# Down weights of the expert loop issued by ScalarE on its own DMA queue

### What does this kernel compute?

```python
def moe(x, router_w, router_bias, w_gate, w_up, w_down, sw_gate, sw_up, sw_down):
    ...
    def expert_block(args):
        b_tok, b_w, e = args
        xb = xt[b_tok]
        h = jax.nn.silu(xb @ w_gate[e]) * (xb @ w_up[e])
        return (h @ w_down[e]) * b_w[:, None].astype(xt.dtype)
    ...
    routed = jax.ops.segment_sum(y_rows.reshape(rows, d), row_tok, num_segments=t)
    shared = (jax.nn.silu(xt @ sw_gate) * (xt @ sw_up)) @ sw_down
    return (routed + shared).reshape(bsz, s, d)
```

### Which lines change?

SyncE issues gate and up alone in the loop. The down loads are issued by ScalarE, behind its copy of the upper half of y, and go to ScalarE's own queue. SyncE still issues the first down loads of each layer, and those at the start of a further pass. The number and the size of the loads are the same.

```diff
-            def group(base, it):
+            def group(base, it, down=False):
 
                 for u in range(2):
 
                     sp.wait_ge(m["gu_full"], (base - 1) * 2 + u + 1)
                     for s in (2 * u, 2 * u + 1):
                         expert_load(sp, m, l, it * NSLOT + s, s)
+                    if not down:
+                        continue
                     sp.wait_ge(m["y_hi_full"], (base - 1) * 2 + u + 1)
                     for s in (2 * u, 2 * u + 1):
                         sp.dma_start(ew[:, s, 2 * EW:3 * EW], down_src(l, it * NSLOT + s)).then_inc(m["d_in"][s], 16)
...
                 with sp.Fori(1, npass) as ps:
-                    with sp.Fori(0, NE // NSLOT) as it:
+                    group(ps * (NE // NSLOT), 0, down=True)
+                    with sp.Fori(1, NE // NSLOT) as it:
                         group(ps * (NE // NSLOT) + it, it)
...
                         act.wait_ge(m["y_hi_full"], n + 1)
                         nc.scalar.activation(y_top[:, 512:1024], bank[5][:, :], ACT.Copy, scale=slot_gate[:, u:u + 1])\
                           .then_inc(m["y_hi"], 1)
+                        if not (last and v == 1):
+                            for s in (2 * u, 2 * u + 1):
+                                act.dma_start(ew[:, s, 2 * EW:3 * EW], down_src(l, it * 2 * NSLOT + (v + 1) * NSLOT + s))\
+                                   .then_inc(m["d_in"][s], 16)
```

### Where does the old version spend its time?

The page is one execution under the profiler, slowest core; times in us unless marked ns, Lnnn a source line. Parts: engine busy times, 40 slices in busy tenths (PEclk is TensorE's granted clock), DMA queues, the critical chain, the costliest instruction groups (busy, mean ns, idle before and its releaser), DMA issues.

```text
span 1272.6 us, 17092 instructions
## 1 busy us (share of the span) xinstructions
PE 1263.1 (99%) x6793; PEld 682.9 (54%) x6793; DVE 523.8 (41%) x1071; ACT 193.7 (15%) x330; POOL 46.7 (4%) x76
## 2 busy tenths in 40 slices
PE   9999999999999999999999999999999999999997
PEld 8774754444554444454487657455444445444443
DVE  5994633333333333333327255333333333333324
ACT  3231211111111111111122312111111111111112
POOL 6200100000000000000010001000000000000000
PEclk9999999999999999999999999999999999999999
DMA  9775969999999999999953277899999999999993
GB/s 339 214 289 213 421 250 416 422 422 422 422 422 422 423 421 422 422 422 421 378 179 131 107 289 310 362 416 421 422 422 422 422 422 422 422 422 422 422 421 133
DMA packets 76105, 463.47 MB, mean 364 GB/s; under 512 B 8544, under 2 KB 9888, under 8 KB 25376
## 3 DMA queue, kind: packets, MB, share of 16 engines
q1 hardware_dynamic: 75920, 462.37, 89.5%
q10 hardware_dynamic: 144, 0.52, 0.1%
HBM read 456.51 MB, written 6.36 MB: 364 GB/s over the span
## 4 chain that ended last, share of the span: by engine, by line
PE 98%; DVE 1%; DMA 1%; ACT 0%; issue 0%; DVEq 0%; SPq 0%
PE bank L1108 35%; PE bank L1140 18%; PE bank L1038 11%; PE bank L1059 9%; PE bank L627 5%; PE bank L641 4%; PE bank L984 2%; PE bank L704 2%; PE bank L720 2%; PE bank L1119 1%; PE bank L731 1%; PE bank L1073 1%; PE bank L1047 1%; PE bank L839 1%; PE bank L930 1%; DMA hT<-in_x_turned 1%
## 5 line engine op out<-in xcount | busy, mean ns | idle before, releaser
L1140 PE MATMUL bank<-expert_weights,hiddenT 128*64 128x512 f32 x1024 | 233.8, 598 | 0.0
L1108 PE MATMUL bank<-expert_weights,hT 128*64 128x512 f32 x1024 | 225.3, 592 | 0.0
L1108 PE MATMUL bank<-expert_weights,weight_ring 128*64 128x512 f32 x1024 | 225.2, 592 | 0.0
L1952 DVE TENSOR_TENSOR hidden<-silu_gate,bank 128x256 f32<-128x256 f32 x64 | 27.0, 421 | 329.9 <-ACT silu_gate L1354 329.9
L1108 PEld LDWEIGHTS bank<-expert_weights,weight_ring 128*64 128x64 f32 x1024 | 73.6, 137 | 146.2 <-issue 146.2
L1108 PEld LDWEIGHTS bank<-expert_weights,hT 128*64 128x64 f32 x1024 | 73.4, 137 | 145.3 <-issue 145.0
L1140 PEld LDWEIGHTS bank<-expert_weights,hiddenT 128*64 128x64 f32 x1024 | 67.8, 136 | 118.3 <-issue 110.0
L1059 PE MATMUL bank<-onehot_r,h_top 128*128 128x256 f32 x512 | 125.2, 287 | 0.0
L1059 PE MATMUL bank<-onehot_r,h_low 128*128 128x256 f32 x512 | 119.5, 277 | 0.0
L1038 PE MATMUL bank<-y_top,onehotT_r 128*128 128x512 f32 x264 | 112.1, 425 | 0.0
L1038 PE MATMUL bank<-y_low,onehotT_r 128*128 128x512 f32 x264 | 104.5, 396 | 0.0
(11 more groups left out here) (379 smaller groups left out, 1080.0 us busy)
## 6 DMA issues: line engine op xcount, KB each, us to landing
expert_weights<-in_exp_w_gate SPq DMA_DIRECT2D x128, 1024.0 KB, 11.0
expert_weights<-in_exp_w_up SPq DMA_DIRECT2D x128, 1024.0 KB, 13.2
expert_weights<-in_exp_w_down SPq DMA_DIRECT2D x128, 1024.0 KB, 12.6
weight_ring<-in_w_in_even SPq DMA_DIRECT2D x5, 2048.0 KB, 10.3
weight_ring<-in_w_out SPq DMA_DIRECT2D x4, 2048.0 KB, 7.6
weight_ring<-in_w_in_odd SPq DMA_DIRECT2D x4, 2048.0 KB, 10.0
s_c<-expert_weights SPq DMA_DIRECT2D x1, 3072.0 KB, 10.5
expert_weights<-s_c SPq DMA_DIRECT2D x1, 3072.0 KB, 11.0
```

The costliest lines, as they stand in the source:

```text
L1108: last_mm = nc.tensor.matmul(bank[6][a * CAP:(a + 1) * CAP, :].rearrange("p (w f) -> p w f", w=2), xq[:, c, s0:s0 + CAP], ew_gu(2 * u + a, c),
L1140: last_mm = nc.tensor.matmul(bank[b][a * CAP:(a + 1) * CAP, :], hm[:, j, a * CAP:(a + 1) * CAP], ew_d(2 * u + a)[:, j, half * 512:(half + ...
L1952: nc.vector.tensor_tensor(hslot[:, :], sg[:, :], bank[6][:, DE:2 * DE], ALU.mult)\
```

### What were the times without the change?

| what | value |
|---|---|
| median of 3 | 1274.24 us |
| profiled execution: time, span | 1274.31 us, 1272.6 us |
| PE, ACT, DVE busy | 1263.1, 193.7, 523.8 us |
| granted clock of TensorE | 0.999 |
| DMA over the whole span | 463.47 MB, 364 GB/s |
| second layer: last up load issued, gate and up matmuls of its pair begin | 1227.81 us, 1246.98 us |

### Did it help?

Change in run time: +0.57%.

The changed kernel takes 1281.54 us (median of 4 runs, 1281.07 to 1282.35) against 1274.24 us: ratio 1.0057, 95% interval 1.0045 to 1.0069. The profiled execution took 1281.31 us with a span of 1279.6 us, 7.0 us more than before.

A forecast was written before the change was run, and what follows sets the result against it. TensorE was taken to set the pace (14.78 us a pair, loads 14.91 us); losses of 4.3 and 2.9 us at the layers' ends gave 1274.2 + 7.2 = 1281.4 us, stated as 1281; range 1273.9 to 1287 us.

The forecast's parts named there:

- The direction: Whole kernel: the change makes it slower, chance 0.54, against 0.43 for same and 0.03 for faster.
- the overtaking: Expert loop: down loads (2.1 MB, 5.0 us of full rate) no longer queue behind gate and up but take half the rate.
- the total: Both layers: losses of 4.3 and 2.9 us, together 7.2 us, taking 1274.2 us to 1281.4 us.
- TensorE sets the pace and the loads fall behind a little: Expert loop: TensorE takes 14.78 us for a pair, its six loads 14.91 us at 422 GB/s.
- The down loads start 0.7 us later, behind ScalarE's copy: Expert loop: down loads are issued about 0.7 us later, after ScalarE's copy of y, with nothing of ScalarE's on the path.
- Two filled queues share evenly: DMA engines in the loop: assumed, with no row showing it, to split evenly between two filled queues.
- Gate and up land 5.0 us later: Last gate and up loads of each layer: they land 5.0 us later while down loads take half the engines.
- The loss is 5.0 us less what the last pair has to spare: End of each layer: 5.0 less 0.7 gives 4.3 us, then 5.0 less 2.1 gives 2.9 us.
- The other side: service by age, or a higher rate with two queues: DMA engines: service by age or slightly over 422 GB/s keeps loads in time, 1274.3 us; chance of same 0.43.

### Why was the prediction right?

The predicted 1281 us met the measured 1281.54 us, against 1274.24 us before. The main cause of the 7.3 us is the order of service: down loads on a queue of their own take half of the DMA engines from gate and up loads that were issued before them and are needed sooner. The up load of the second expert of a pair then lands last and late, 21 us after its issue at the end of the layers where it had been 18.4 and 17.1 us, and TensorE waits for it. The direction, the overtaking and the total were as forecast. How the total is made up was not: part of it is lost pair by pair and not in the last pair, and that the sum still came out right is luck.

- **TensorE sets the pace and the loads fall behind a little (14.78 against 14.91 us for a pair).** Right. Before, the landing time of the second up load of a pair crept from 13.0 us early to 18.4 us at the end of layer 1, without ever being late. Of this 1.4 us came in one step, from 16.8 to 18.2 us at the third pair from the end; why is not shown. The 0.7 us that the last pair had to spare, which the forecast counts with, contain that step.
- **The down loads start 0.7 us later, behind ScalarE's copy.** Wrong, without effect: the issue starts at 607.34 us, the copy at 607.33 us. ScalarE's queue doesn't wait for the copy ahead of it to end.
- **Two filled queues share evenly.** Assumed then, shown now: from 596 to 606 us SyncE's queue moved 2.15 MB and ScalarE's 2.06 MB, together as much as the one queue before (4.18 MB), and in the middle of the loop the rate stayed at 422 GB/s. The Trainium skill ("DMA: Bandwidth & Descriptors", section "🔬 Queues, rings and completion order") says that each DMA engine takes turns between the queues it has work for, a packet at a time; the trace agrees, with 51.8% against 49.6% of the engines.
- **Gate and up land 5.0 us later.** True in part. It is the second expert's up load, the last of the pair, that lands much later. At the same place early in both loops (the ninth pair that the loop loads) its up load went from 14.5 to 17.7 us in layer 1 (issued at 289.6 and 289.8 us) and from 14.4 to 20.4 us in layer 2 (issued at 917.3 and 920.2 us): 3.2 and 6.0 us, where 5.0 us was forecast. The first expert's up load of the same pairs went from 10.5 to 10.1 us and from 10.5 to 11.4 us. As TensorE needs both, the later one decides. Why the layers differ is open; a second queue is not needed for all of it, since with all these loads on ScalarE's one queue the second up load took 15.0 and 16.2 us at this place.
- **The loss is 5.0 us less what the last pair has to spare: 4.3 us in layer 1, 2.9 us in layer 2.** The sum (7.2 us) was near the measured 6.8 us, but the parts were not: 2.7 and 4.1 us. The lateness doesn't arise in the last pair alone. As soon as the up load lands too late for TensorE's next pair, it holds TensorE to the pace of the DMA engines: 14.91 instead of 14.79 us for each pair, for 9 pairs in layer 1 and 20 in layer 2. By the starts of the products that makes 0.8 and 2.3 us; the first 0.4 us in each layer cost nothing, as they only took the head start that the weight load had on its product. The last pair, which has no gather and took 13.05 us, takes 14.9 us too, 1.8 to 1.9 us more in each layer. The layer whose loads were delayed more reached that state sooner and lost more, although it had more to spare before.
- **The other side: service by age, or a higher rate with two queues.** Neither happened.

That it is the order, and neither ScalarE nor the second queue, four kernels show. With all loads of the loop issued by ScalarE on one queue the time was 1275.0 us (ratio 1.0006, 0.9997 to 1.0016). With gate and up on ScalarE's queue and down on SyncE's it was 1282.26 us, the loss as before. With the two queues split by expert, each with gate, up and down in the old order, it was 1274.24 us. With down loads of half the size on the changed kernel's queues, which leaves out part of the weights, it was 1274.25 us.

### What carries over to other kernels?

Where the DMA engines are nearly full, a second queue gives no rate and takes away an order: sort loads into queues so that none with a far deadline shares the engines with an earlier one that has a near deadline. Here, on one queue, the last down loads of the first layer landed at most 16.6 us after their issue and were wanted 22 us after it, while the last up load had 0.7 us to spare. Before moving a load to another queue, add up, for every load, its issue time and its time to landing and compare that with the time at which it is wanted, at the end of the loop and not at the median, since a deficit of 0.12 us for each pair builds up over the loop; and read a loss from the distance between iterations, as waits of a tenth of a microsecond don't show in an engine that is given as 99% busy.

### What did the runs show of the hardware that was not expected?

- A DMA issue in ScalarE's stream behind an activation started with it, not after it: 607.34 and 607.33 us, while the activation ran for 0.69 us. So not even this delay was added. The copy only reads PSUM, and the load goes to the weights, so nothing here depends on that order.
- Two queues at once moved exactly what one did: 422 GB/s from 450 to 550 us, before and after. The Trainium skill ("DMA: Bandwidth & Descriptors", section "Issuing engines are not separate DMA queues") says that loads issued by different engines run on the same 16 DMA engines and interleave; the trace agrees, with the shares of the two queues, 51.8% and 49.6%, adding up to about what one queue had alone (101.0%).
- The median time from issue to landing fell while the kernel became slower: gate from 11.0 to 10.0 us, up from 13.2 to 13.0 us, down from 12.6 to 10.2 us (those that ScalarE issues). What landed much later, 21.0 us where it had been 15.3 us in the middle of the second layer, was the last load of each pair, and that is the one TensorE waits for.
- Of the 6.8 us lost in the two loops the profile attributes 3.3 us to a wait for DMA, and TensorE's busy time even grows, from 1263.1 to 1265.9 us: waits of about 0.1 us don't appear as idle time, as the ends of matmuls in the profile are modelled. The gate and up products of one pair are given as 7.09 us where they were 7.04 us.
